# Two expert retrievals: the limit on row gathers in flight falls in steps over the last 48

### Which function is being tuned?

```python
# layer 0: gated MLP mixer + retrieval; layer 1: window attention + retrieval
def peer_layer(h, w_query, keys_1, keys_2, expert_u, expert_v):
    ...                                  # 8 heads, top 16 of 128*128 experts each: idx, gate
    def token_block(args):
        xc, ic, gc = args
        u_sel = expert_u[ic]
        a = jax.nn.gelu(jnp.einsum('td,thkd->thk', xc, u_sel)) * gc
        v_sel = expert_v[ic]
        return jnp.einsum('thk,thkd->td', a, v_sel)
```

### What was edited?

`flights(left)` is the limit when `left` gathers of the layer are still to be issued, this one included. Before: none in effect, then 5 for the last 24. After: 11 at 48, 10 for 47 to 40, 9 for 39 to 32, 8 for 31 to 24, 7 for 23 to 16, 6 for 15 to 8, 5 for the last 7. Order, buffers and data stay.

```diff
-LATE = 24
+LATE = 48
...
         def flights(left):
 
-            return 5 if left <= LATE else 2 * TOPK * ROUNDS[0]
+            return 5 + left // 8 if left <= LATE else 2 * TOPK * ROUNDS[0]
```

### What does the profiler show before the change?

The page is one execution under the profiler, slowest core; times in us unless marked ns, Lnnn a source line. Parts: engine busy times, 40 slices in busy tenths (PEclk is TensorE's granted clock), DMA queues, the critical chain, the costliest instruction groups (busy, mean ns, idle before and its releaser), DMA issues. The chain is left out here.

```text
span 869.9 us, 8279 instructions; the slowest of 8 cores (850.6 to 869.9 us)
## 1 busy us (share of the span) xinstructions
PE 555.6 (64%) x2855; PEld 217.5 (25%) x2855; DVE 492.5 (57%) x1107; ACT 220.5 (25%) x463; POOL 421.1 (48%) x447
## 2 busy tenths in 40 slices
PE   3999999855574443533444478977775555554656
PEld 1457975433221010100000023312342010000101
DVE  4766999575767685867765400200359464553431
ACT  4755964223111201121120122310321202102010
POOL 6207600074565655655556756352037755554153
PEclk9899999988875555555555599999987655555558
DMA  9999889999999999999999999697999999999697
GB/s 262 328 332 332 308 288 311 345 321 276 349 332 329 319 319 330 316 324 324 341 330 317 328 320 327 222 303 239 315 313 324 334 322 325 294 327 317 228 317 255
DMA packets 62228, 270.63 MB, mean 311 GB/s; under 512 B 7364, under 2 KB 7748, under 8 KB 58348
## 3 DMA queue, kind: packets, MB, share of 16 engines
q0 software_dynamic: 55824, 202.76, 71.6%
q1 hardware_dynamic: 6364, 67.36, 23.7%
HBM read 269.83 MB, written 0.26 MB: 310 GB/s over the span
## 5 line engine op out<-in xcount | busy, mean ns | idle before, releaser
L486 POOL DMA_INDIRECT arena<-in_u_table,arena x192 | 183.1, 954 | 292.8 <-DVE arena L1028 140.8
L1438 PE MATMUL acc<-raw,arena 128*64 128x512 f32 x424 | 168.4, 883 | 135.3 <-DMA raw<-in_v_table,arena 129.2
L1028 DVE SCALAR_TENSOR_TENSOR arena<-arena,mid 128x1024 f32<-128x1024 f32 x128 | 156.0, 1219 | 126.0 <-DMA arena<-in_u_table,arena 125.2
L1438 PE MATMUL acc<-arena 128*64 128x512 f32 x344 | 134.3, 867 | 104.8 <-DMA arena<-in_v_table,arena 102.5
L498 POOL DMA_INDIRECT raw<-in_v_table,arena x106 | 101.3, 955 | 60.5 <-PE acc L1438 28.3
L695 ACT ACTIVATE arena<-arena 128x4 f32<-128x4 f32 x48 | 9.9, 205 | 407.3 <-DVE arena L1028 407.3
L498 POOL DMA_INDIRECT arena<-in_v_table,arena x86 | 81.4, 947 | 37.2 <-issue 17.3
L762 DVE TENSOR_TENSOR wsp<-raw,wsp 128x2048 bf16<-128x2048 f32 x36 | 86.6, 2440 | 20.1 <-ACT wsp L529 20.1
L1438 PEld LDWEIGHTS acc<-raw,arena 128*64 128x64 f32 x424 | 32.4, 176 | 260.8 <-issue 214.2
L1028 DVE SCALAR_TENSOR_TENSOR arena<-arena,pair 128x1024 f32<-128x1024 f32 x48 | 58.5, 1218 | 33.2 <-DMA arena<-in_u_table,arena 32.7
L1438 PEld LDWEIGHTS acc<-arena 128*64 128x64 f32 x344 | 25.3, 174 | 202.3 <-issue 176.1
(11 more groups left out here) (273 smaller groups left out, 610.9 us busy)
## 6 DMA issues: line engine op xcount, KB each, us to landing
raw<-in_stream SPq DMA_DIRECT2D x25, 2048.0 KB, 16.2
wsp<-in_stream SPq DMA_DIRECT2D x5, 2048.0 KB, 20.3
arena<-in_u_table,arena POOLq DMA_INDIRECT x192, 17.8
raw<-in_stream SPq DMA_DIRECT2D x4, 512.0 KB, 8.9
raw<-in_v_table,arena POOLq DMA_INDIRECT x106, 18.9
arena<-in_v_table,arena POOLq DMA_INDIRECT x86, 18.4
xres<-in_x_main SPq DMA_DIRECT2D x1, 512.0 KB, 5.9
arena<-in_mix_main POOLq DMA_DIRECT2D x1, 512.0 KB, 14.3
```

Source lines behind the costliest of these rows:

```text
L486: pool.indirect_dma_start(u_rows[g % U_RING], None, u_tables[layer], bass.IndirectOffsetOnAxis(ap=expert[:, r, k:k + 1], axis=0)) \
L1028: nc.vector.scalar_tensor_tensor(u_rows[g % U_RING], u_rows[g % U_RING], 1.0, x_, ALU.mult, ALU.mult, accum_out=dots[:, r, k:k + 1]).then_ ...
L1438: mm = nc.tensor.matmul(acc_[OWN * half:OWN * half + OWN, :], diag[v % DIAGS], v_row(layer, v)[:, 512 * half:512 * half + 512], start=laye ...
```

### How fast was the old version?

| | before |
|---|---|
| median of 3 runs | 871.01 us (870.72 to 875.55) |
| profiled execution, slowest core (core 5) | span 869.9 us |
| spans of the 8 cores | 850.6 to 869.9 us |
| PE / DVE / ACT / POOL busy | 64% / 57% / 25% / 48% |
| moved by DMA | 270.63 MB, mean 311 GB/s |
| of it gathers (queue 0) | 202.76 MB |
| us from issue to landing, median: u, v gather | 17.8, 18.4 to 18.9 |

### What was expected?

The prediction took the landing of gathers to bound the kernel where the change acts. It counted 2.0 us from layer 1 and 2.5 from layer 0, 4.5 us off 871.0, giving 866.5 us, range 861 to 871.5.

### Faster or slower?

New time over old: 0.9904, so faster.

| | before | after |
|---|---|---|
| median, all runs of either kernel up to then | 873.38 us (870.72 to 875.55, 6 runs) | 865.84 us (862.48 to 885.87, 6 runs) |
| ratio, 95% interval | | 0.9904 (0.9881 to 0.9927) |
| spans of the 8 cores in the profiled execution | 850.6 to 869.9 us | 852.4 to 862.3 us |
| POOL's longest pause in layer 0's tail, any core | 15.92 us | 5.86 us |
| DMA idle from 500 us to the end, mean of 8 cores | 23.3 us | 14.7 us |

The kernel is faster by 0.96%, that is 8.4 us (6.4 to 10.4). The ratio leaves out two executions after, of 871.95 and 885.87 us, in which the cores of one die ran at a lower clock than the others. The two medians in the table are 7.5 us apart, as the median after has these two in it.

A forecast was written before the change was run, and what follows sets the result against it.

The forecast's parts named there:

- The sudden fall, not the small limit, starves the engines.: In the tails, 5 in flight still gives a DMA share of 0.96; the limit dropping at once to 5 empties the engines.
- some 14 in layer 1: Layer 1's tail: gathers in flight, from 25.34 us issue to landing and a u and v pair every 3.70 us.
- The holes, put at 6.6 us in each layer, 13.2 in all.: DMA time lost on core 5: shares 0.49 and 0.20 in layer 1, 0.34 over 10 us in layer 0.
- The discount from 13.2 to 4.5 us.: Both tails: only part of the lost DMA time returns, 2.0 us of layer 1 and 2.5 of layer 0's 6.6.
- has to be worked off in any case: In the holes, part of the engines was still working off a backlog, so not all 13.2 us comes back.
- used the bandwidth: Cores without a hole at that moment took the bandwidth; for this sharing layer 1's 4.0 us was halved to 2.0.
- was busy for 9.26 of the 10 us: Layer 0's hole: PE was working nearly throughout, a reason why not all of the lost DMA time comes back.
- uneven engines need a deep queue: 48th to 25th last gather: limit 11 to 8 idles fast engines, 0.2 us per gather, 880 us; slower by over 1%: 0.06.

### Why was the prediction right, and where its sizes were off?

**Outcome.** I forecast 4.5 us off, 866.5 us, within 1%. Measured: 0.9904 (0.9881 to 0.9927), 8.4 us off, 865.84 us. Direction, main mechanism and class held; the sum was about half of what came. That 865.84 lies so near to 866.5 is luck: the forecast starts from 871.0, the median of three runs, and with six the kernel before stands at 873.38 us; and the interval reaches beyond the 1%.

**Main cause.** The sudden fall of the limit to 5 let the 16 DMA engines of each core run dry in the tail of either retrieval, while POOL waited 12 to 17 us for a gather whose last part lay on a lagging engine: in layer 0's hole the rate of core 5 was down to 16 to 33 GB/s for 4.5 us, about one engine's share of the usual 320. The steps keep the others supplied while the lagging ones catch up, so the later rows are fetched ahead. DMA idle from 500 us on, in one execution of each kernel, fell from 23.3 to 14.7 us at the mean core, by 8.6 us; the slowest core's time fell by 8.4 us (6.4 to 10.4). With the steps in layer 0 alone the ratio was 0.9961 (0.9937 to 0.9984), in layer 1 alone 0.9952 (0.9926 to 0.9977). The holes are not all of it: against steps that end at 5 before the last 24 gathers, and leave no hole either, the change still wins 2.7 us (0.5 to 5.0), for a reason that the runs don't show.

**"The sudden fall, not the small limit, starves the engines."** Right for the larger part. With the steps moved to the 72nd to 25th last gather and 5 in flight for the whole of the last 24, the ratio was still 0.9947 (0.9921 to 0.9974), 4.7 of the 6.6 us that the change won on the same chip, and 3.1 of 6.0 us by the mean span of the 8 cores. Falling by steps to 8 and then at once to 5 gave only 0.9964 (0.9937 to 0.9991), with shares of 0.80 and 0.63 at the fall. The 2.7 us between the first of these and the change come from the 8, 7 and 6 in flight over the last 24, or from what the lower limit costs before them; which of the two isn't settled. The number in flight, put at some 14 in layer 1, was 16 by the landing times on core 5 at 805.26 us. So the first step, to 11, is a fall as well: POOL paused for 10.21 us there, but at shares of 0.99 and 0.94.

**The holes, put at 6.6 us in each layer, 13.2 in all.** That was core 5, the slowest and worst. Over all cores the idle time that vanished was 5.3 us between 500 and 590 us and 3.2 us from 760 us on. Reading the base from one core made it too large.

**The discount from 13.2 to 4.5 us.** This term was mis-sized: it took away two thirds, where 8.5 us of idle time vanished and 8.4 us came. It rested on three reasons:
- A backlog "has to be worked off in any case", so the time in which a few engines worked is not regained. It is true that the backlog moved on in the hole: on core 5 a row landed every 1.27 us there. But the backlog costs nothing while it is worked off beside full engines: with steps the share stayed at 0.94 to 1.00 on core 5 through a pause of POOL of 10.21 us, and the rows behind layer 0's hole then took 36.0 us in place of 38.5 at the mean core.
- Other cores "used the bandwidth". In layer 0 there were hardly any to use it: all eight stood in the hole at nearly the same time. The rates of the eight cores, summed for 550 to 560 us, are 1545 GB/s before and 2546 after. In layer 1 the holes lay further apart; the lowest sum is 2259 GB/s at 810 to 820 us, 2595 after. Still, something of this kind is there: by the mean span of the 8 cores the change won 6.0 us (4.6 to 7.5) on the second chip, where 7.4 us of idle vanished.
- PE "was busy for 9.26 of the 10 us" in layer 0. It was, but in the next 40 us of core 5 it had 9.8 us free, and the last row's copy moved from 604.7 to 601.3 us at the median core.

By layer, I counted 2.5 us for layer 0 and 2.0 for layer 1. With the steps in layer 0 alone 3.4 us came (1.4 to 5.6), in layer 1 alone 4.2 us (2.0 to 6.5): layer 1, which I had halved, was short by about half.

**The other side: "uneven engines need a deep queue", 880 us.** It did not happen. With 11 to 8 gathers in flight the shares are 0.94 to 1.00 on core 5. Taking the limit away altogether, the deepest queue that the buffers allow, gave 0.9970 (0.9936 to 1.0003), no better than the steps: the same drain then came after the last gather, and the pause between layer 0's last and layer 1's first gather was 58.7 us at the median core, against 46.0 us with the fall to 5. But a cost of limiting too early isn't ruled out: steps that begin 24 gathers sooner were 2.7 us slower than the change.

### What carries over to other kernels?

Let a limit on transfers in flight come down in small steps, here by one per eight gathers. A sudden fall made the issuing engine wait for a transfer held up on one DMA engine while the others ran dry; even a fall by 3 at once left shares of 0.80 and 0.63. With no limit at all the same drain came behind the last gather. To size such a change, sum (1 - DMA share) over the stretches and take the mean of all cores, not the slowest core's worst stretch. Set it against the mean core's time, and don't count on all of it: here 6.0 us came of 7.4, but only 3.1 of 6.5 with the steps moved ahead. A long wait of the issuing engine is no loss in itself: look at the DMA share beside it. And where the profile names what ended a wait that has several conditions, check when each was met: here it named a PE step, and it was the landing of a gather.

### What did the runs show of the hardware that I had not expected?

- The spread between the engines is large. In layer 0's hole on core 5, POOL had issued its last gather at 544.45 us, with 13 in flight by their landing times. Engines ran out from 551 us on, and about one was still at work alone for 4.5 us up to 559.25 us. The Trainium skill, page "DMA: Bandwidth & Descriptors", section "Two DMAs through the same engine are not ordered", says that nothing orders DMAs across the 16 engines; the view of 550 to 560 us is in keeping with it, with 16 to 33 GB/s in its last part. Why one lags is not shown here.
- That engine worked at a steady pace: a gather landed every 1.27 us. With a sixteenth of each 0.5 MB gather on it, this is 26 GB/s, an estimate.
- From POOL's first gather after the hole (557.62 us) to the return of the rate (559.25 us) it took 1.6 us on core 5.
- All cores fell into layer 0's hole within a few us: the mean share of the eight was 0.54 between 550 and 560 us, and each POOL issued again between 551.9 and 563.5 us.
